# Experts sorted by load and run in three loops of falling width; the relative bias table copied 16 times and read in 8 transfers

**Profiler page.** One profiled execution on the slowest core, in us unless ns is written; L12 is line 12 of the kernel. 1 busy time (PEld: TensorE's weight loads), 2 busy tenths in 40 slices (PEclk: granted clock), 3 DMA queues, 4 the chain that ended last, 5 costly groups with the idle time before them and its releaser, 6 DMA issues.

```text
span 2259.6 us, 29848 instructions
## 1 busy us (share of the span) xinstructions
PE 2076.0 (92%) x11244; PEld 1762.1 (78%) x11244; DVE 685.7 (30%) x1885; ACT 410.6 (18%) x826; POOL 220.8 (10%) x363
## 2 busy tenths in 40 slices
PE   6389898899999999998999897999999999999983
PEld 5268656688888888886776576889999999999982
DVE  7289662311330124012595713310000000000005
ACT  3331362111000000004214522110110110110112
POOL 1232231000002000200023200100000000000100
PEclk9799698999999999999997998899999999999995
DMA  4685443112225122423164311337667667667742
GB/s 143 110 255 128 119 145 148 64 63 78 75 78 154 56 75 70 130 93 113 47 130 134 109 62 36 136 97 232 202 211 242 207 206 246 207 205 247 248 136 80
DMA packets 100571, 311.60 MB, mean 138 GB/s; under 512 B 14464, under 2 KB 31584, under 8 KB 99264
## 3 DMA queue, kind: packets, MB, share of 16 engines
q1 hardware_dynamic: 75184, 224.80, 30.3%
q0 software_dynamic: 25296, 85.57, 13.7%
HBM read 264.22 MB, written 43.73 MB: 136 GB/s over the span
## 4 chain that ended last, share of the span: by engine, by line
PE 84%; DVE 7%; ACT 4%; issue 2%; another core or an unknown queue 2%; DMA 1%; POOL 0%; POOLq 0%; DVEq 0%; ACTq 0%
PE pair L686 41%; PE pair L1155 28%; PE pair L708 2%; PE pair L1110 1%; PE pair L836 1%; PE pair L832 1%; PE pair L885 1%; PE pair L856 1%; ACT phase L1371 1%; PE pair L778 1%; DVE phase L1611 1%; DVE kin L1578 1%; PE pair L871 1%; DVE phase L1610 1%
## 5 line engine op out<-in xcount | busy, mean ns | idle before, releaser
L686 PE MATMUL pair<-x_res,ring 128*128 128x272 f32 (+2 forms) x2816 | 657.3, 395 | 21.2 <-ACT x_res L1223 19.8
L686 PEld LDWEIGHTS pair<-x_res,ring 128*128 128x128 f32 x2816 | 537.8, 192 | 136.7 <-issue 24.3
L1155 PE MATMUL pair<-phase,ring 128*128 128x176 f32 x4224 | 635.0, 313 | 8.6 <-DVE phase L2036 7.7
L1155 PEld LDWEIGHTS pair<-phase,ring 128*128 128x128 f32 x4224 | 631.7, 190 | 10.7 <-issue 10.7
L686 PE MATMUL pair<-phase,ring 128*128 128x272 f32 x832 | 193.8, 393 | 0.0
L686 PEld LDWEIGHTS pair<-phase,ring 128*128 128x128 f32 x832 | 157.9, 190 | 32.8 <-issue 0.4
L2036 DVE TENSOR_TENSOR phase<-sg,pair 128x176 f32<-128x176 f32 x88 | 29.7, 338 | 437.2 <-ACT sg L1524 437.2
L686 PE MATMUL pair<-cat,ring 128*128 128x272 f32 x512 | 117.9, 393 | 2.4 <-ACT cat L1450 2.4
L686 PEld LDWEIGHTS pair<-cat,ring 128*128 128x128 f32 x512 | 97.1, 190 | 22.7 <-ACT cat L1450 2.8
L1524 ACT ACTIVATE sg<-pair 128x176 f32<-128x176 f32 x88 | 27.9, 317 | 378.5 <-PE pair L1155 378.5
L1998 DVE TENSOR_TENSOR phase<-sg,pair 128x544 f32<-128x544 f32 x22 | 15.9, 722 | 229.7 <-PE pair L686 229.7
(11 more groups left out here) (412 smaller groups left out, 1822.3 us busy)
## 6 DMA issues: line engine op xcount, KB each, us to landing
ring<-w_gu_t SPq DMA_DIRECT2D x220, 512.0 KB, 3.7
ring<-w_dn_t SPq DMA_DIRECT2D x80, 704.0 KB, 4.2
ring<-w_in_t SPq DMA_DIRECT2D x28, 512.0 KB, 3.5
phase<-s_scratch POOLq DMA_DIRECT2D x8, 1444.0 KB, 7.6
ring<-w_ple_t SPq DMA_DIRECT2D x16, 640.0 KB, 4.0
s_scratch<-phase POOLq DMA_DIRECT2D x16, 512.0 KB, 4.8
ring<-w_out_t SPq DMA_DIRECT2D x16, 512.0 KB, 5.2
gathered_x<-phase POOLq DMA_DIRECT2D x12, 512.0 KB, 10.8
```

What stands on the lines that cost most here:

```text
L686: last = mm(pair[s][0:rows, 512 * half:512 * half + b - a], w(kc), rhs(kc)[:, a:b], start=(i == 0), stop=(i == len(kcs) - 1))
L1155: last = mm(pair[s][:, 512 * j:512 * j + CAP], w[:, 128 * kc:128 * kc + 128], src[:, kc, :], start=(kc == 0), stop=(kc == kn_ - 1))
```

**Timings so far.**

- median of 3 runs: 2258.27 us (2251.8 to 2260.01)
- profiled execution, its own time: 2261.18 us
- its span: 2259.6 us
- granted clock of TensorE, mean: 0.94

**Reference program.**

```python
def moe_swiglu(x, w_router, b_router, w_gate, w_up, w_down):
    logits = (x @ w_router).astype(F32) + b_router.astype(F32)
    top_vals, top_idx = lax.top_k(logits, TOP_K_EXPERTS)
    probs = jax.nn.softmax(top_vals, axis=-1)
    gates = jnp.sum(jax.nn.one_hot(top_idx, N_EXPERTS, dtype=F32) * probs[..., None], axis=-2)
    y = jnp.zeros_like(x)
    for e in range(N_EXPERTS):
        y = y + gates[..., e:e + 1].astype(x.dtype) * swiglu(x, w_gate[e], w_up[e], w_down[e])
    return y
```

**Change tried.** It has two parts.

*The bias table.* `f_scratch` holds 16 copies in place of 128, and `rbias` is read in eight transfers of 16 partitions each, each from its own offset. The loads of `rel_rows` and `rel_tk` count on `consts_in`.

*The experts.* The row buffer has capacities by place in place of one for all: one place of 176 rows, three of 164, four of 140. TensorE adds ten passes that sum the tokens of each expert over all tiles; VectorE sorts the experts by this count (ties by number), and looks up for each expert its place, its capacity and its first row, and for each place its expert. The last goes into `ptab`, whose page numbers are no longer needed. The chain from ranks to places takes `ord_e`, `base_e` and `cap_e` where constants stood, and a fourth quantity, the capacity, for both choices of a token. All five engines run three loops of 1, 3 and 4 experts in place of one of 8; the matmuls and elementwise operations of a loop are as wide as its capacity. SyncE reads the number of the block from `ptab` for each expert, after a wait on `perm_ready`. The overflow is what is above the expert's own capacity.

```diff
+FR = 16
+GROUPS = ((1, 176), (3, 164), (4, 140))
+CAPS = [cap for count, cap in GROUPS for _ in range(count)]
+STARTS = [sum(count for count, _ in GROUPS[:i]) for i in range(len(GROUPS))]
+BASES = [sum(CAPS[:i]) for i in range(NE)]
...
-            pool.dma_start(fdram.ap(), frow[0:NH, :].unsqueeze(1).to_broadcast([NH, 128, BW])).then_inc(f_out, 16)
+            pool.dma_start(fdram.ap(), frow[0:NH, :].unsqueeze(1).to_broadcast([NH, FR, BW])).then_inc(f_out, 16)
             spill(0, 0)
             spill(0, 1)
             pool.wait_ge(f_out, 16)
             pool.wait_ge(spill_e, 96 * 2)
-            pool.dma_start(rbias[:, :, :], bass.AP(fdram, 127, [[BW - 1, 128], [128 * BW, NH], [1, SEQ]])).then_inc(rbias_in, 16)
+            for a in range(128 // FR):
+                pool.dma_start(rbias[FR * a:FR * a + FR, :, :],
+                               bass.AP(fdram, 127 - FR * a, [[BW - 1, FR], [FR * BW, NH], [1, SEQ]])).then_inc(rbias_in, 16)
...
                     with sp.Fori(0, count) as e:
-                        blk = e + first
+                        if first is None:
+                            blk = sp.value_load(ptab[0:1, bass.ds(e, 1)], min_val=0, max_val=NE + 1)
+                        else:
+                            blk = e + first
...
+                    for tt in range(TT):
+                        rows = 128 if tt < 4 else NS
+                        last = mm(bank(6)[:, 128:128 + NE], one[0:rows, :], sel[0:rows, tt, :], start=(tt == 0), stop=(tt == TT - 1))
                     last.then_inc(rank_mm, 1)
...
-                    with pe.Fori(0, NE) as e:
+                    for g, (count, cap) in enumerate(GROUPS):
+                        done = STARTS[g]
+                        with pe.Fori(0, count) as e:
...
-                                    last = mm(pair[s][:, 512 * j:512 * j + CAP], w[:, 128 * kc:128 * kc + 128], src[:, kc, :],
+                                        last = mm(pair[s][:, 512 * j:512 * j + cap], w[:, 128 * kc:128 * kc + 128], src[:, kc, 0:cap],
...
-                    link(V.tensor_tensor(order, rank, cc(C_E1), ALU.add))
+                    for g, (count, cap) in enumerate(GROUPS):
+                        at = STARTS[g]
+                        V.memset(caps[:, at:at + count], float(cap))
+                        link(V.memset(bases[:, at:at + count], float(BASES[at] - at * cap)))
+                    link(V.tensor_scalar(iota, cst[:, C_E1:C_E1 + NE], 1.0 / ORD, None, ALU.mult))
+                    link(V.tensor_tensor(key, iota, caps, ALU.mult))
+                    link(V.tensor_tensor(bases, bases, key, ALU.add))
+                    link(V.scalar_tensor_tensor(key, cst[:, C_E1:C_E1 + NE], -1.0 / (16 * ORD), bank(6)[:, 128:128 + NE], ALU.mult, ALU.add))
+                    link(V.tensor_tensor(versus, bc(key, 1, NE), bc(key, 2, NE), ALU.is_gt))
+                    link(V.tensor_reduce(pos.unsqueeze(2), versus, AX.X, ALU.add))
+                    V.tensor_scalar(ord_e, pos, float(ORD), None, ALU.mult)
+                    link(V.tensor_tensor(versus, bc(pos, 2, NE), bc(iota, 1, NE), ALU.is_equal))
+                    link(V.tensor_tensor(picked, versus, bc(caps, 1, NE), ALU.mult))
+                    V.tensor_reduce(cap_e.unsqueeze(2), picked, AX.X, ALU.add)
+                    link(V.tensor_tensor(versus, versus, bc(bases, 1, NE), ALU.mult))
+                    V.tensor_reduce(base_e.unsqueeze(2), versus, AX.X, ALU.add).then_inc(dve_step, 1)
+                    steps[0] += 1
+                    dve.wait_ge(dve_step, steps[0])
+                    link(V.tensor_tensor(versus, bc(pos, 1, NE), bc(iota, 2, NE), ALU.is_equal))
+                    link(V.tensor_tensor(versus, versus, bc(iota, 1, NE), ALU.mult))
+                    link(V.tensor_reduce(perm.unsqueeze(2), versus, AX.X, ALU.add))
+                    link(V.tensor_scalar(perm, perm, float(first_block(l)), None, ALU.add))
+                    V.tensor_copy(ptab[0:1, 0:NE], perm[0:1, :]).then_inc(perm_ready, 1)
+                    ee = lambda t: bc(t, 1, TT)
+                    link(V.tensor_tensor(order, rank, ee(ord_e), ALU.add))
...
-                        for what, o in ((rank, r01), (cc(C_EC), b01), (gts, g01)):
+                        for what, o in ((rank, r01), (ee(base_e), b01), (gts, g01), (ee(cap_e), c01)):
...
-                    link(V.tensor_scalar(ok01, r01, float(CAP), None, ALU.is_lt))
+                    link(V.tensor_tensor(ok01, r01, c01, ALU.is_lt))
```

More of the change, by code:

```diff
@@ L205, in build @@
         over = small(NE)
-        v01, r01, b01, g01, ok01, ix01 = (small(2) for _ in range(6))
+        v01, r01, b01, g01, c01, ok01, ix01 = (small(2) for _ in range(7))
+        key, pos, cap_e, base_e, ord_e, iota, perm, caps, bases = (cut(NE) for _ in range(9))
+        versus, picked = (cut(NE * NE).rearrange("p (e f) -> p e f", e=NE) for _ in range(2))
         ovs = cut(1)
@@ L449, in blocks @@
                                          src.rearrange("o p c -> p (o c)")).then_inc(w_loaded[(n + k) % RING], 16)
-                blocks(n, first_block(l), experts(l))
+                if l == 0:
+                    blocks(n, first_block(l), experts(l))
+                else:
+                    sp.wait_ge(perm_ready, 1)
+                    blocks(n, None, NE)
                 if l == 1:
@@ L609, in _ @@
                     spill(1, 1)
[L611 removed]
+            nc.gpsimd.memset(one[:, :], 1.0).then_inc(ones_set, 1)
             pool.wait_ge(xt_ready, TT)
@@ L1107, in rows_in @@
                             kc = 4 * i + q_
-                            o = pair[s][:, 512 * (q_ // 2) + CAP * (q_ % 2):][:, 0:CAP]
-                            for ct, rows in enumerate(C_ROWS):
+                            o = pair[s][:, 512 * (q_ // 2) + CAP * (q_ % 2):][:, 0:cap]
+                            for ct, rows in enumerate(c_rows(cap)):
                                 last = nc.tensor.transpose(o[:, 128 * ct:128 * ct + rows], xgt[0:rows, ct, 128 * kc:128 * kc + 128],
@@ new lines, in _, with held, tile_in @@
+                    for g, (count, cap) in enumerate(GROUPS):
+                        done = STARTS[g]
+                        with pe.Fori(0, count) as e:
+                            def held(s, seen):
+                                pe.wait_ge(emptied[s], e * MOE_USES[s] + (c0[s] + done * MOE_USES[s] + seen))
+                            def tile_in(k):
+                                nn = n + k
+                                pe.wait_ge(w_loaded[nn % RING], e * (16 * BLOCK_JOBS // RING) + (done * (16 * BLOCK_JOBS // RING) + 16 * (nn // RING + 1)))
+                                return ring[:, nn % RING, :]
+                            held(3, 0)
+                            for kind, i, s, seen in moe_plan():
+                                if kind == "down" and i == 0:
+                                    for s2, n2 in ((0, 3), (1, 3), (2, 3), (3, 2)):
+                                        held(s2, n2)
+                                if kind == "xg" and i == 0:
+                                    pe.wait_ge(xg_in, e * 32 + (done * 32 + 64))
+                                if kind == "yg" and i == 0:
+                                    for s2, n2 in ((3, 3), (0, 4), (1, 4), (2, 4)):
+                                        held(s2, n2)
+                                if (kind, i) != ("yg", 1):
+                                    held(s, seen)
+                                if kind == "xg":
+                                    rows_in(i, cap)
+                                    continue
+                                if kind == "yg":
+                                    rows = c_rows(cap)[i]
+                                    for kc in range(KC):
+                                        last = nc.tensor.transpose(pair[s][0:rows, 128 * kc:128 * kc + 128],
+                                                                   yT[:, kc, 128 * i:128 * i + rows], ident)
+                                    last.then_inc(filled[s], 1)
+                                    continue
+                                for j in range(2):
+                                    w = tile_in((2 * i if kind == "up" else 2 * FT + 2 * i) + j)
+                                    src, kn_ = (xg, KC) if kind == "up" else (hidg, FT)
+                                    for kc in range(kn_):
+                                        last = mm(pair[s][:, 512 * j:512 * j + cap], w[:, 128 * kc:128 * kc + 128], src[:, kc, 0:cap],
+                                                  start=(kc == 0), stop=(kc == kn_ - 1))
+                                        if kc == 0:
+                                            last.then_inc(jobs_begun, 1)
+                                last.then_inc(filled[s], 1)
@@ L1971, in _ @@
                     V.tensor_copy(idx[:, 0:2 * TT], ixf(b01)).then_inc(idx_ready, 1)
-                    link(V.tensor_scalar(over, rank, float(CAP), None, ALU.is_ge))
```

(1 more changed line is left out.)

174 lines of the change are left out of this document (75 added, 99 removed).

**Forecast.** TensorE was taken as the bound (two matmul lines, 69% of the chain), with a hole near the start. Terms summed to -102.8 us: 2261.2 to 2158.4, stated as 2156 against the median; range 2146 to 2166.

**After the run.** The kernel now needs 4.7% less time.

| | before | after |
|---|---|---|
| median of the runs | 2258.95 us (2251.8 to 2260.01, 4 runs) | 2150.51 us (2147.17 to 2154.91, 4 runs) |
| profiled execution, its own time | 2261.18 us | 2154.91 us |
| its span | 2259.6 us | 2153.3 us |
| mean granted clock | 0.940 | 0.944 |

The ratio of the medians is 0.9528, 95% interval 0.9500 to 0.9555: 4.7% faster. The forecast was 2156, its own range 2146 to 2166, and up to 2184 with rivals 1 to 3.

What follows compares the result with a forecast made beforehand.

Steps and rivals of the forecast that it cites:

- hole: Near the start, VectorE's 36.97 us wait for the spill queued behind the bias table's copy goes, and TensorE gains it: -37.0 us.
- passes: Expert matmul passes at 164 and 140 columns take 139.6 and 120.4 ns instead of 149.2: -76.0 us (74 to 77).
- shorter transposes: In the experts, transposes have a narrower short half, and silu and product before the down tiles shrink: -1 us (0 to 2).
- VectorE's chain: Sorting and capacity operations added to the routing arithmetic, which TensorE waits for, are paid in full: +5.9 us (5 to 7.5).
- clock behind the pause: TensorE, idle about 7 us for the routing chain, resumes at the lower clock level: +1.8 us (0 to 2.5).
- clock in the rows out: Transposes between experts fall to the lower clock in one more expert: +1.5 us (0 to 11).
- loop ends: Two more loop ends and entries on TensorE from three expert loops: +2 us for both (0 to 6.3).
- Rival 1: The start's hole closes only in part, as later spill transfers are late: 2166 to 2176, whole hole 2193; chance 0.12.
- Weights in time: Expert weight tiles, loaded five tiles (9.65 us) ahead, still land before use at narrower widths: cost nothing (0 to 3 us an expert).
- Rival 2: Weight loads bound the four narrow experts, deciding from a landing time of 9.65 us: 3 us an expert, 2168; chance 0.10.
- rival 3: Expert edges cost more: 3.16 us at both loop ends and lower clock in most transposes: 2170; chance 0.08.
- Rival 4: One expert exceeds its capacity, so the fallback runs all dense blocks at 544 columns: about 4094 us; chance 0.02.

Runs made afterwards that it cites:

- e1: Kernel before with only the bias table changed (16 copies, eight reads): 2217.12 us, ratio 0.9825.
- e2: Changed kernel with 128 copies of the bias table and one read again, so only the experts' part: 2184.90 us, ratio 0.9686.
- e10: Changed kernel with 64 copies of the bias table, read in two transfers, in place of 16 and eight: 2162.05 us, ratio 0.9581.
- e4: Changed kernel with all three expert loops at 176 columns: 2225.90 us, ratio 0.9857.
- e5: Changed kernel with the last expert's first set of gathers issued later, in its down stage instead of its up stage: 2146.89 us, ratio 0.9524.
- e8: Changed kernel with both the last expert's gathers in its down stage and the fallback flag waited for ahead of the expert loop: 2140.72 us, ratio 0.9494.
- e11: Changed kernel with 32 copies of the bias table, read in four transfers, in place of 16 and eight: 2152.82 us, ratio 0.9538.
- e6: Changed kernel with TensorE asking for the fallback flag behind all PLE tiles and waiting for it ahead of the expert loop: 2141.76 us, ratio 0.9504.
- e7: Changed kernel with capacities 162, 144 x3, 132 x4 in place of 176, 164 x3, 140 x4: 2104.89 us, ratio 0.9333.
- e3: Kernel before with its 2560 KB bias table copy issued behind the first spill in place of ahead of it: 2246.49 us, ratio 0.9958.
- e9: e8 with the capacities of e7: 2094.16 us, ratio 0.9275.

**Why the prediction was right, step by step.**

| term of the sum | forecast | measured | by |
|---|---|---|---|
| hole | -37.0 | -37.3 | L772 at 82.82 for 120.09; e1, e2, e10 |
| passes | -76.0 | -79.2 | 139.2 and 119.2 ns up, 120.5 down |
| shorter transposes | -1.0 | -1.3 | L1141 3.37 and 3.19 for 3.45 |
| VectorE's chain | +5.9 | +6.25 | router to L715 after the flag |
| clock behind the pause | +1.8 | +3.5 | 10.41 us for 7.60; L1141 4.35 for 3.65 (the second not shown to be the pause's) |
| clock in the rows out | +1.5 | +3.3 | windows over their like: 81.29 and 80.40 over 79.93, 70.65 over 69.14 |
| loop ends | +2.0 | 0 | e4: periods 85.30 to 85.32 |
| stall of the last expert | 0 | +3.2 | e5 |
| sum | -102.8 | -101.6 | |
| between projection and router | 0 | -3.7 | scatter, below |

- **The hole.** Right in size and in cause. "By its bytes 55.4 us becomes 6.9" gave 8.8; the four sizes run, 8.8, 15.7, 29.2 and 55.4 us, lie near one line of 2 us and 21 ns a KB, so a fixed part was left out. It hid in the 14 us of cover. Rival 1 is false: the last L524 was issued at 82.28 and nothing waited for it.
- **Widths.** The right rows, with one size off. I interpolated the up pass at 140 to 120.4 ns and at 164 to 139.6; the up passes take 41.96 / 352 = 119.2 and 49.00 / 352 = 139.2. The down passes are slower, 26.49 / 176 = 150.5 at 176 and 21.21 / 176 = 120.5 at 140, and L778's 117.2 at 136 lies on their line. I had drawn mine from an up pass at 176 to that one, 0.80 ns a column, where both kinds fall by 0.83. That is where the 3 us lie: 10.0 and 30.0 ns saved a pass for 9.6 and 28.8, in the down tiles as in the up tiles. At 132 columns the up pass is 39.62 / 352 = 112.6 ns: no floor appears.
- **Weights in time.** Rival 2 is false for the experts inside the loops, down to 132 columns: 270 GB/s at 0.79 and 282 at 0.81 were nowhere waited for. Of rival 3 the first half, the loop ends, is false; its second, the lower clock in most transposes, did not come in the changed kernel (3 rounds of 7), but did in e8, e10 and e11 (5, 4 and 4). Rival 2 has a part that did come. The step that failed is the cover, "5.0 + 1.3 or + 3.4 is under 9.65", for the last expert. I had counted rows in, rows out and weights, but not that the last expert issues the gathers of L662 beside its up tiles. Before, a tile lasted 2.39 us and TensorE waited for none; at 1.93 it does. In 2030 to 2042 the tiles took 10.2 us to land, over the 9.65 that I gave as the point from which it decides.
- **Routing chain.** Right, and paid in full as said; e6 shows that the order of the waits, not the arithmetic, makes it cost.
- **The clock.** Right in sign, undersized twice. The start behind the flag costs 2.8 us. "TensorE is now idle, so it resumes at the lower clock level" holds: in all seven profiles with the longer pause (after, e2, e4, e5, e7, e10, e11; 4.55 to 6.23 us) the 32 passes behind it took 9.49 to 10.42 us, behind the short one of 1.26 to 1.28 (before, e1, e3) 7.60, and in e6, e8 and e9, without a pause, 7.50. So the price was 1.9 to 2.8 us, and the 1.8 its low end. The first expert's transposes, 0.7 us more, were wrongly put down to the pause with it: they took 3.65 or 3.66 in before, e1 and e3, but 3.88 to 4.60 in e6, e8 and e9, which have no pause; their cause is open. For the rows out, "no row says why that one" is still so, but the profiles together say when: of the seven rounds with 16 transposes, those over 3 us are 1, 1, 1 and 0 in the four kernels with all experts at 176 columns (before, e1, e3, e4), and 3, 3, 3, 2, 2, 5, 3, 4 and 4 in the nine with narrower ones (after, e2, e5 to e11). That is 3 rounds of 28 against 29 of 63. So it comes with the narrower experts, and e4, which differs from the changed kernel in the widths alone, has none: it is a cost of the widths, 1.2 to 1.7 us for each round, and not one more by chance as I had put in. Why these rounds and not others stays open. After, e2 and e5 have it in the same three (1, 2, 7), e10 and e11 in the same four (2, 3, 4, 6).
- **Loop ends.** The 2 us were a midpoint below 3.16, a row of a skipped block and not of a loop end. The measured cost is nothing. The rule on taken branches (the Trainium skill, Runtime: NRT & Kernel Launch, Instruction fetch mechanics) speaks of a branch whose target is outside the fetched pages. Whether any target here is, no run shows. TensorE's chain does not show a stall at either end.
- **Rival 4** did not come: no dense block ran.

The sum of the terms against the profiled 2261.2 gives 2159.6, near the forecast's 2158.4 partly by luck, because misses cancel: passes -3.2 and loop ends -2.0 against clock and stall, +6.7. To the spans' 106.3 that leaves 4.7: 0.3 more at the start, 0.6 behind the loop, and the 3.7 of the middle, which I don't take for a part of the change. Here are nine profiles (before, after, e2 and e4 to e9) whose code from that projection to the router differs at most in the reads of the table; the stretch took 1259.2 to 1269.1 us (e1, e10 and e11, alike in this too, took 1265.4, 1259.8 and 1265.7; e3, with its wait of 26.62 us, 1279.9):

| before | e4 | after | e7 | e2 | e9 | e8 | e6 | e5 |
|---|---|---|---|---|---|---|---|---|
| 1269.1 | 1265.9 | 1265.4 | 1265.1 | 1262.4 | 1262.2 | 1262.0 | 1259.9 | 1259.2 |

**What to carry to other kernels.**

A copy in a queue costs what stands behind it, not what itself is late: price it as its landing time less the time until the next one's reader asks, and shrink its bytes before you move it, since moving it hands the wait to the next in line. When an engine's tile gets shorter, its cover for loads gets shorter in proportion; look for the one iteration that has other traffic beside the weights, the last one here, and not at the mean rate. And look at what a wait guards: the flag was needed only ahead of the expert loop, and asking for it there gave back 8.4 us in one profile against another.

**What the runs showed of the hardware.**

- The copy from eight partitions to scratch ran at 2560 KB in 55.4 us, 47 GB/s, with its time nearly linear in the bytes from 320 KB on (8.8, 15.7 and 29.2 us for 320, 640 and 1280 KB). The reads of the same table into 128 partitions, 2048 KB, took 10.9 us in e3.
- TensorE's granted clock was at 0.50 for the 4.3 us behind a pause of 6.2 us (32 passes of 272 columns in 10.41 us, not 7.50). Behind pauses of 4.55 to 4.83 us (e4, e5, e7, e10, e11) they took 9.49 to 10.17, behind 1.28 (before) 7.60. The 32 passes behind the products of 8 columns took 9.01 to 9.29 us in six profiles and 7.60 in the seven others, with no pause before them in any.
- Code that is the same in seven profiles (after, e4 to e9) took 1259.2 to 1265.9 us for one stretch. One profile against another can't tell under some 7 us there; the landmarks of a stretch in which clock and waits agree can tell 0.1.
- The windows of 5 us in which TensorE waited for weight tiles of the last expert show DMA shares of 1.02 and 1.03 with 359 and 364 GB/s, right behind one of 1.02 and 413 GB/s in which it did not yet wait. 336 GB/s at 0.96 did not make it wait.
